# Two rounded score products on doubled operands in layer 0's windowed attention

### What is the reference?

```python
s_win = jnp.einsum('bqhgd,bkhd->bhgqk', qb, kb).astype(jnp.float32) * scale
s_win = jnp.where(valid, s_win, -jnp.inf)
s_ctx = jnp.einsum('bqhgd,bkhd->bhgqk', qb, kc).astype(jnp.float32) * scale
p = softmax_with_sink(jnp.concatenate([s_win, s_ctx], -1), sink_b).astype(v.dtype)
o = (jnp.einsum('bhgqk,bkhd->bqhgd', p[..., :3 * BLOCK], vb)
     + jnp.einsum('bhgqk,bkhd->bqhgd', p[..., 3 * BLOCK:], vc))
...
def softmax_with_sink(s, sink):
    m = jnp.maximum(jnp.max(s, -1, keepdims=True), sink)
    p = jnp.exp(s - m)
    return p / (jnp.sum(p, -1, keepdims=True) + jnp.exp(sink - m))
```

### What does the change do?

The float32 query and key tiles are no longer operands of TensorE. GpSimd rounds the keys of a head into the upper half of `k_twice`; ScalarE rounds the same keys into its lower half; VectorE subtracts the rounded keys from the exact ones into `k_lo`. The queries of a step are rounded by GpSimd into the upper half of `q_both` and again into `q_row`, and VectorE writes what rounding left out into the lower half of `q_both` (`rest_q`). A key chunk is `k_twice` with `q_both` plus `k_lo` with `q_row`, and the row of maxima is now row 64 of `q_row`, against ones in `k_lo`. The maxima products use `k_twice` and `q_both`. The zero filling of the query tiles by ScalarE and of the key tiles by VectorE is dropped, and GpSimd fills `k_lo` and `q_row`.

```diff
-        q_round = [st.sb(f"q_round{b}", [P, A_GROUP, P], F32R) for b in range(2)]
-        k_round = [st.sb(f"k_round{b}", [P, TALL], F32R) for b in range(2)]
+        q_both = [st.sb(f"q_both{b}", [P, A_GROUP, P], F32R) for b in range(2)]
+        q_row = [st.sb(f"q_row{b}", [P, A_GROUP, P], F32R) for b in range(2)]
+        k_twice = [st.sb(f"k_twice{b}", [P, TALL], F32R) for b in range(2)]
+        k_lo = [st.sb(f"k_lo{b}", [P, TALL], F32R) for b in range(2)]
...
+                for b in range(2):
+                    nc.gpsimd.memset(k_lo[b][A_HD:P, :].bitcast(F32), 0.0).then_inc(zeros_ready, 1)
+                    nc.gpsimd.memset(q_row[b][A_HD:P, :, :].bitcast(F32), 0.0).then_inc(zeros_ready, 1)
+                pool.wait_ge(zeros_ready, 4)
+                for b in range(2):
+                    nc.gpsimd.memset(k_lo[b][A_HD:VW, :].bitcast(F32), 1.0).then_inc(ones_ready, 1)
...
+                        if b == 1:
+                            pool.wait_ge(key_scored, i * CHUNKS + AHEAD)
+                            st.settle(pool)
+                        nc.gpsimd.tensor_copy(k_twice[b][0:A_HD, :], k[b][0:A_HD, :]).then_inc(k_rounded, 1)
                         for s, (b_s, blk) in enumerate(PAIR):
                             if b_s == b:
                                 if blk in (0, FIRST):
                                     pool.wait_ge((q_first_in if blk == 0 else q_in)[b], 16 * i + 16)
                                 pool.wait_ge(scored, (i * STEPS + s + 1) * A_GROUP)
                                 st.settle(pool)
-                                nc.gpsimd.tensor_copy(q_round[s % 2][0:A_HD, :, :], q[b][0:A_HD, :, blk * P:(blk + 1) * P]).then_inc(q_rounded, 1)
+                                pool.wait_ge(key_scored, i * CHUNKS + AHEAD + (before[s - 1] if s else -len(keys_of(STEPS - 1))))
+                                st.settle(pool)
+                                nc.gpsimd.tensor_copy(q_both[s % 2][0:A_HD, :, :], q[b][0:A_HD, :, blk * P:(blk + 1) * P]).then_inc(q_rounded, 1)
+                                nc.gpsimd.tensor_copy(q_row[s % 2][0:A_HD, :, :], q[b][0:A_HD, :, blk * P:(blk + 1) * P]).then_inc(q_row_ready, 1)
...
-                            pe.wait_ge(q_rounded, i * STEPS + s + 1)
-                            pe.wait_ge(k_rounded, 2 * i + b + 1)
+                            pe.wait_ge(q_split, i * STEPS + s + 1)
+                            pe.wait_ge(k_doubled, 2 * i + b + 1)
                         pe.wait_ge(max_ready, u + 1)
-                        qb, a = q_round[s % 2][:, h, :], ps_a[h % 2]
+                        qb, kb, a = q_both[s % 2][:, h, :], k_twice[b], ps_a[h % 2]
                         if tiles:
-                            nc.tensor.matmul(a[:, at:BANK], qb, k_round[b][:, tiles[0] * P:(tiles[-1] + 1) * P], start=True, stop=False)
+                            nc.tensor.matmul(a[:, at:BANK], qb, kb[:, tiles[0] * P:(tiles[-1] + 1) * P], start=True, stop=False)
                             masked = [(t, m) for t, m in ((blk - 1, 0), (blk + 1, 1)) if t in tiles]
                             for t, m in masked:
                                 c = at + (t - tiles[0]) * P
                                 nc.tensor.matmul(a[:, c:c + P], ident_h[:, :], mask_h[:, m * P:(m + 1) * P],
                                                  start=False, stop=(t, m) == masked[-1])
-                        nc.tensor.matmul(a[:, BANK:BANK + CTX], qb, k_round[b][:, SEQ:TALL], start=True, stop=True).then_inc(scored, 1)
+                        nc.tensor.matmul(a[:, BANK:BANK + CTX], qb, kb[:, SEQ:TALL], start=True, stop=True).then_inc(scored, 1)
...
                         if c == 0:
-                            if blk in (0, FIRST):
-                                pe.wait_ge((q_first_in if blk == 0 else q_in)[b], 16 * i + 16)
+                            pe.wait_ge(q_row_ready, i * STEPS + s + 1)
                             pe.wait_ge(row_ready, i * STEPS + s + 2)
+                            pe.wait_ge(k_split, 2 * i + b + 1)
                         pe.wait_ge(exp_done, i * CHUNKS + n + 1)
                         mask = {blk - 1: 1, blk + 1: 0}.get(t) if t < NT_X and blk < NT_X else None
-                        last = nc.tensor.matmul(ps_b[n % 2][:, :], k[b][:, t * P:(t + 1) * P], q[b][:, :, blk * P:(blk + 1) * P],
-                                                start=True, stop=mask is None)
+                        nc.tensor.matmul(ps_b[n % 2][:, :], k_twice[b][:, t * P:(t + 1) * P], q_both[s % 2][:, :, :], start=True, stop=False)
+                        last = nc.tensor.matmul(ps_b[n % 2][:, :], k_lo[b][:, t * P:(t + 1) * P], q_row[s % 2][:, :, :],
+                                                start=False, stop=mask is None)
...
-                act.wait_ge(zeros_full, 1)
-                for b in range(2):
-                    for h in range(A_GROUP):
-                        nc.scalar.activation(q[b][A_HD:P, h, :], zeros[A_HD:P, :], ACT.Copy).then_inc(q_zeroed, 1)
...
+                    def double_k(b):
+                        act.wait_ge(k_rounded, 2 * i + b + 1)
+                        nc.scalar.activation(k_twice[b][A_HD:P, :], k[b][0:A_HD, :], ACT.Copy).then_inc(k_doubled, 1)
+
+                    double_k(0)
                     sink_part(0)
                     for s in range(STEPS):
+                        if s == STEPS // 2 - 2:
+                            double_k(1)
...
-                    nc.vector.memset(k[b][A_HD:P, :], 0.0).then_inc(k_zeroed, 1)
-                for b in range(2):
-                    nc.vector.memset(k_round[b][A_HD:P, :].bitcast(F32), 0.0).then_inc(zeros_ready, 1)
-                    nc.vector.memset(q_round[b][A_HD:P, :, :].bitcast(F32), 0.0).then_inc(zeros_ready, 1)
...
-                        nc.vector.tensor_scalar(q[b][A_HD:VW, :, blk * P:(blk + 1) * P], ps_m[0:1, :].rearrange("p (h q) -> p h q", h=A_GROUP),
+                        nc.vector.tensor_scalar(q_row[s % 2][A_HD:VW, :, :], ps_m[0:1, :].rearrange("p (h q) -> p h q", h=A_GROUP),
...
+                    def rest_k(b):
+                        dve.wait_ge(k_rounded, 2 * i + b + 1)
+                        nc.vector.tensor_tensor(k_lo[b][0:A_HD, :], k[b][0:A_HD, :], k_twice[b][0:A_HD, :], ALU.subtract).then_inc(k_split, 1)
+
+                    def rest_q(s):
+                        b, blk = PAIR[s]
+                        dve.wait_ge(q_rounded, i * STEPS + s + 1)
+                        nc.vector.tensor_tensor(q_both[s % 2][A_HD:P, :, :], q[b][0:A_HD, :, blk * P:(blk + 1) * P],
+                                                q_both[s % 2][0:A_HD, :, :], ALU.subtract).then_inc(q_split, 1)
+
+                    rest_k(0)
+                    rest_q(0)
                     maxima(0)
                     for s in range(STEPS):
                         if s + 1 < STEPS:
+                            if s + 1 == STEPS // 2:
+                                rest_k(1)
+                            rest_q(s + 1)
                             maxima(s + 1)
```

More of the change, by code:

```diff
@@ L697, in stage_window_attention @@
     FILL = (dr["y"].shape[0] // P - FILL_AT + 1) // TURNS
-    FIRST = 2
+    FIRST, AHEAD = 2, 3
     with Stage(nc, "wat") as st:
@@ L709, in stage_window_attention @@
         outs = [st.sb(f"outs{b}", [P, A_GROUP, A_HD]) for b in range(2)]
-        raw, top, denom, inv = (st.sb(n, [P, A_GROUP]) for n in ("raw", "top", "denom", "inv"))
+        raw, denom, inv = (st.sb(n, [P, A_GROUP]) for n in ("raw", "denom", "inv"))
+        top = st.sb("top", [P, A_GROUP], F32R)
         diff, sink_exp = ([st.sb(f"{n}{b}", [P, A_GROUP]) for b in range(4)] for n in ("diff", "sink_exp"))
@@ L716, in stage_window_attention @@
         filled = st.sem("filled")
-        sinks_in, sink_ready, zeros_full, k_zeroed, q_zeroed, zeros_ready, ones_ready, const_ready, q_rounded, k_rounded, scored, max_ready, top_ready, diff_ready = (
-            st.sem(n) for n in ("sinks_in", "sink_ready", "zeros_full", "k_zeroed", "q_zeroed", "zeros_ready", "ones_ready", "const_ready", "q_rounded", "k_rounded", "scored", "max_ready", "top_ready", "diff_ready"))
+        sinks_in, sink_ready, zeros_full, zeros_ready, ones_ready, const_ready, q_rounded, q_row_ready, q_split, k_rounded, k_doubled, k_split, scored, max_ready, top_ready, diff_ready = (
+            st.sem(n) for n in ("sinks_in", "sink_ready", "zeros_full", "zeros_ready", "ones_ready", "const_ready", "q_rounded", "q_row_ready", "q_split", "k_rounded", "k_doubled", "k_split", "scored", "max_ready", "top_ready", "diff_ready"))
         row_full, row_ready, key_scored, exp_done, sink_exp_done, pv_full, inv_step, out_done = (
@@ L767, in _ @@
             def _(pool):
-                pool.wait_ge(k_zeroed, 2)
                 for b in range(2):
-                    nc.gpsimd.memset(k[b][A_HD:VW, :], 1.0).then_inc(ones_ready, 1)
-                    pool.wait_ge(ones_ready, b + 1)
```

(25 more changed lines are left out.)

### What does the profiler show before the change?

How to read it: one execution, slowest core, us unless ns; L and a number is a source line. 1 busy time by engine, 2 the same in 40 slices (tenths; PEclk the granted TensorE clock), 3 DMA queues, 4 the chain that set the end, 5 groups by cost and what they waited for, 6 DMA issues and landing times. The chain is left out here.

```text
span 3688.6 us, 38249 instructions
## 1 busy us (share of the span) xinstructions
PE 3117.0 (85%) x13922; PEld 1532.9 (42%) x13922; DVE 1165.7 (32%) x1754; ACT 785.2 (21%) x1353; POOL 695.7 (19%) x538
## 2 busy tenths in 40 slices
PE   3797999978669999995188799999979579999990
PEld 1586666644323333331044444444434333333330
DVE  1322444423330000002721456666633420000007
ACT  1212222211101111111223344444431111111112
POOL 0010000012200000001400255555552100000004
PEclk7898999989779999997599899999999789999995
DMA  7222231252278999875611000000014189999945
GB/s 318 83 71 58 95 110 69 82 203 102 115 312 340 385 383 419 342 296 219 258 67 23 8 12 12 15 12 12 11 53 159 60 353 384 379 393 368 379 172 199
DMA packets 180442, 676.15 MB, mean 183 GB/s; under 512 B 40913, under 2 KB 67793, under 8 KB 157617
## 3 DMA queue, kind: packets, MB, share of 16 engines
q1 hardware_dynamic: 147376, 588.86, 41.3%
q10 hardware_dynamic: 19792, 47.27, 3.4%
q0 software_dynamic: 13104, 37.76, 2.9%
HBM read 582.76 MB, written 101.02 MB: 185 GB/s over the span
## 5 line engine op out<-in xcount | busy, mean ns | idle before, releaser
L2188 PE MATMUL moe_ps_g<-moe_wgu,moe_xT 128*64 128x512 f32 x2240 | 508.1, 595 | 4.3 <-DMA moe_wgu<-in_moe_w_up 4.3
L1312 POOL TENSOR_TENSOR mla_acc<-mla_acc,mla_probs 128x512 f32<-128x512 f32 x256 | 345.0, 1362 | 116.4 <-ACT mla_probs L1502 116.1
L2322 DVE COPY moe_aT<-moe_ps_a 128x256 f32<-128x256 f32 x108 | 45.8, 424 | 746.4 <-PE moe_ps_a L2198 746.4
L2188 PE MATMUL moe_ps_g<-first_wgu,moe_xT 128*64 128x512 f32 x1216 | 278.8, 601 | 2.2 <-ACT moe_xT L2266 2.2
L2188 PEld LDWEIGHTS moe_ps_g<-moe_wgu,moe_xT 128*64 128x64 f32 x2240 | 155.2, 137 | 294.4 <-issue 292.3
L2152 POOL DMA_INDIRECT first_rows<-scratch_h,ff_tokens x55 | 54.7, 994 | 1155.2 <-PE moe_ps_x L2175 1033.9
L1502 ACT ACTIVATE mla_probs<-mla_ps_b 128x512 f32<-128x512 f32 x320 | 190.9, 596 | 343.5 <-PE mla_ps_b L1397 334.7
L2211 PE MATMUL moe_ps_y<-moe_wd,moe_aT 128*64 128x512 f32 x1120 | 254.3, 596 | 0.5 <-DVE moe_aT L2322 0.5
L1561 DVE TENSOR_REDUCE mla_top<-mla_ps_a 128x1 f32<-128x1280 f32 x128 | 190.4, 1487 | 97.5 <-PE mla_ps_a L1371 97.1
L2272 ACT ACTIVATE moe_silu<-moe_ps_g 128x256 f32<-128x256 f32 x108 | 41.5, 384 | 738.7 <-PE moe_ps_g L2188 738.7
L835 PE MATMUL wat_ps_b<-wat_q,wat_k 128*128 128x512 f32 x336 | 178.0, 623 | 5.3 <-DVE wat_q L942 5.2
(11 more groups left out here) (289 smaller groups left out, 4383.4 us busy)
## 6 DMA issues: line engine op xcount, KB each, us to landing
moe_wgu<-in_moe_w_gate SPq DMA_DIRECT2D x45, 2048.0 KB, 12.4
moe_wgu<-in_moe_w_up SPq DMA_DIRECT2D x45, 2048.0 KB, 17.4
moe_wd<-in_moe_w_down SPq DMA_DIRECT2D x45, 2048.0 KB, 11.8
first_wgu<-in_moe_w_gate SPq DMA_DIRECT2D x19, 2048.0 KB, 13.5
first_wgu<-in_moe_w_up SPq DMA_DIRECT2D x19, 2048.0 KB, 18.4
first_wd<-in_moe_w_down SPq DMA_DIRECT2D x19, 2048.0 KB, 14.6
scratch_y<-moe_y ACTq DMA_DIRECT2D x216, 128.0 KB, 7.7
mods_w<-in_ada_w SPq DMA_DIRECT2D x8, 2048.0 KB, 23.2
```

The source lines that it names most:

```text
L1312: nc.gpsimd.tensor_tensor(sum_at[:, :], sum_at[:, :], probs[:, here, j, :], ALU.add).then_inc(added[j], 1)
L2188: last = nc.tensor.matmul(ps_g[n % 2][s * UNIT:(s + 1) * UNIT, :], xT[m % 2][:, k, at:at + UNIT], wgu[b][:, :, k, s * HALF:(s + 1) * HALF] ...
```

### How long did it take before?

| what | value |
|---|---|
| median of three runs | 3695.74 us (3694.51 to 3696.12) |
| profiled execution, its own time | 3690.43 us |
| its span | 3688.6 us |
| granted TensorE clock, mean | 0.915 |
| PE busy over the span | 3117.0 us (85%) |
| DVE / ACT / POOL busy over the span | 1165.7 / 785.2 / 695.7 us |
| L835 PE, key scores | 336 products, 178.0 us |
| L849 PE, values | 1344 products, 168.1 us |
| L908 ACT, exponentials | 168, 100.4 us |
| L935 DVE, maxima | 160, 111.3 us |
| first maxima product to last exponential | 336.7 to 746.8 us of the span |

### What happened to the run time?

New time over old: 1.0021, so close to no change.

| | median us | lowest to highest | runs |
|---|---|---|---|
| before | 3697.3 | 3687.59 to 3702.02 | 20 |
| changed | 3704.68 | 3694.89 to 3713.85 | 20 |

The changed kernel takes 1.0021 of the time of before, with a 95% interval of 1.0013 to 1.0029. It is slower, by about 7 us, where 16 us of gain were forecast.

A forecast was written before the change was run, and what follows sets the result against it. TensorE was taken to set the pace of layer 0 attention. Terms of 22 + 3 - 6 + 3 - 6 summed to 16 us gained, to 3680 us, range 3666 to 3692.

The forecast's parts named there:

- The key chunks get shorter by 0.41 us each: Layer 0 attention: two rounded products replace a two-pass float32 product, 0.885 to 0.47 us per chunk, 70 us over 168 chunks.
- Each step gets a hole, because VectorE subtracts the queries only behind its finish: Next step's maxima products wait for VectorE's subtraction, starting near 399.9 while TensorE is ready at 398.75; step late by 0.75 us.
- A step with five key chunks gains 0.9 us: Five-key steps: 1.65 us saved on the other four chunks, 0.75 us late; 22 us gained over 24 steps.
- The start gains 3 us: Stage start: TensorE's 16.5 us wait for ScalarE's zeroing goes, new splitting takes most back; 3 us gained.
- The two-key steps of the context blocks and the changes of key head lose 12 us together: Eight two-key steps lose about 0.8 us each (6 us); key-head changes, with VectorE subtracting keys first, lose another 6 us.
- GpSimd's copies stay hidden: Within each step, GpSimd's second copy of the queries was claimed to be hidden, adding no time.
- The way to the other side that was named: GpSimd late or slowing VectorE: each step waits 2.3 us instead of 1.2, ending about 3724 us; slower overall given 0.10.
- All of this was priced at the full clock, as if a hole cost its own length: Throughout the stage, waits were counted at their length; the clock was mentioned only after an idle stretch at key-head changes.
- a term of 6 us: Changes of key head: VectorE's 1280-column subtraction precedes the queries, about 1.5 us three times, more with the clock; 6 us lost.

### Why was the prediction wrong?

The forecast was 3680 us, 16 us gained; the kernel became 7 us slower. A hole is here a stretch in which TensorE stands idle; the stage, the windowed attention of layer 0, runs in two turns of 20 steps.

- *The key chunks get shorter by 0.41 us each.* Right: two chunks start to start took 1.01 us, so 0.5 us each against 0.885, 0.38 us saved.
- *Each step gets a hole, because VectorE subtracts the queries only behind its finish.* Right, in place and size: the maxima products were forecast about 1.15 us late, and TensorE idled 1.17 us for them.
- *A step with five key chunks gains 0.9 us.* Too much: intervals of 11.64 us became 10.89 to 11.01 us, a gain of 0.63 to 0.75 us.
- *The start gains 3 us.* Right, a little too low: the first wait fell from 16.54 to 12.46 us.
- *The two-key steps of the context blocks and the changes of key head lose 12 us together.* Their holes came, 1.40 and 2.35 us long, but the clock fell just there, so that their own price cannot be read apart.
- *GpSimd's copies stay hidden.* Right within the steps. The way to the other side that was named, GpSimd coming too late or slowing VectorE in every step, did not happen; the kernel became slower by another way.
- *All of this was priced at the full clock, as if a hole cost its own length.* This is the step that failed. The clock was thought of only at the changes of key head, within a term of 6 us. In the profile of the changed kernel TensorE's granted clock is 0.50 from 424 to 450 us and 0.51 from 638 to 664 us, and falls twice more towards the end of the stage. Of the 39 intervals from the finish of one step to that of the next, the ten that touch these stretches grew by 34 us, where 12 us of losses were forecast; the others, the start and the way to the first finish gained 20 us, where 28 were forecast. So most of the miss in this profile, 22 of 30 us, is in the steps that lost the clock. With the old products and holes of 0.97 us in the mean, the clock at 1.00, the same ten intervals grew by 10 us; so about 24 of the 34 us are the lower clock's, by an estimate from the two profiles.

The main cause of the measured outcome: the change nearly halves the time of the key products (0.885 to 0.5 us a chunk) and at the same time puts a hole into nearly every step, 1.13 us in the mean and up to 2.35, and with both TensorE loses its full clock inside the turns. With nothing but VectorE's subtraction moved ahead of the work that finishes an earlier step, the holes inside the turns went, the clock stayed at 1.00 there, and the kernel took 3646.9 us, 0.987 of the time before, against 1.0021 for the change. That the holes bring the fall is thereby shown. That the short products have their part is made likely, not shown beyond doubt: holes of 0.97 us in the mean beside the old long products left the clock at 1.00 (3746.6 us), but they are a little shorter than the change's; and with each pair of rounded products issued twice only some 3 and 7 us at half the clock, behind the longest hole, were left (3741.1 us), but the holes had shrunk to 0.72 us in the mean. No run changed the products alone while the holes kept their length. It is no property of the rounded products: with holes of 2.1 us in the mean the old products lost the clock too, and the kernel took 3893.9 us.

The Trainium skill, "TensorE: Matmul & The Clock Gate", section "Part 1: The HAM clock gate (the "warmup" mystery)", says that the throttled state is the default and that activity of the array releases it; the traces agree, with 0.50 behind the holes and 1.00 where they are closed. Its section "A second HAM failure mode: psum-queue depth-cycling" tells of a kernel where frequent short idles between groups of matmuls make the clock swing; the trace of this case agrees in kind, with 1.05, 1.17, 1.40 and 2.35 us of idle, a step apart, around the fall.

What stays open is what decides whether a hole costs the clock. The profile's busy time does not order the cases: the old kernel with holes of 0.97 us had 19.90 of 24 us busy beside its context blocks at a clock of 1.00, and the change 20.38 of 24 us just before its fall. A product's busy time there is longer than the distance to the next (0.39 us where the next starts after 0.24), so a busy share is not a share of work. Why the size of the loss varies from run to run, with mean clocks from 0.902 to 0.908, wasn't tried.

### What carries over to other kernels?

When a change makes TensorE's work shorter and lets it wait in exchange, do not price the wait at its length alone: look at the steps with the least work, and count the chance that the clock falls to half there. The remedy is the order of the engine that feeds it: here moving one subtraction of 0.69 us ahead of work that could wait turned 7 us of loss into 49 us of gain. And read the granted clock of each stretch before trusting a high busy share, as TensorE got through 92 products in 22.61 us busy of 26, and through 169 in 23.53 us busy once the holes were gone.

### What did the hardware show that was not expected?

- Holes much shorter than a step were enough: 1.05 to 1.40 us of idle once a step preceded 27 us at half the clock, while with each pair issued twice and holes of 0.6 to 0.7 us around it a hole of 2.08 us gave a dip of only about 3 us in one turn and 7 us in the other.
- The price is steep once the clock swings: 1.2 us more of hole per step took the kernel before from 3746.6 to 3893.9 us, 147 us for about 50 us of idle.
- VectorE and GpSimd slow each other at the start of the stage. Timeline of the changed kernel:

```profile
331.21 1.87 DVE L969 TENSOR_TENSOR wat_k_lo<-wat_k,wat_k_twice 64x1280 fp32r<-64x1280 f32 x1 [2.88 <-POOL wat_k_twice L785]
331.69 1.87 POOL L795 CAST wat_q_row<-wat_q 64x512 fp32r<-64x512 f32 x1
```

GpSimd's copy took 1.87 us instead of 0.61 and VectorE's subtraction 1.87 instead of 1.47. The Trainium skill, "SBUF — State Buffer", section "Who interferes with whom", says that a VectorE instruction with two inputs in SBUF contends with a GpSimd instruction that reads SBUF; the trace agrees. In the steps themselves the two copies and the subtraction do not overlap in the change; with the subtraction moved ahead they do, and it takes 0.80 us instead of 0.69.
